# All eight gate/up rows with k outermost in a routed FFN, the inner transposes behind the last bank

## What was changed

`LAST` goes from 3 to 1: rows 0 to 6 have k outermost, and of row 7 alone each bank's completion is signalled, which is the same order. The transposes of the first inner half leave bank 3 and stand behind the first x transposes and the down bias. The down products of the tails for the first two pieces move from behind bank 1 to behind bank 3. ScalarE and VectorE convert the last down piece (NP - 1, the twelfth) ahead of the activation and no longer behind it. VectorE computes the product of the second inner half ahead of the low part of the first. TensorE waits for `up_done` before it transposes x into bank 1, which that signal says has been read.

```diff
-LAST = 3
+LAST = 1
...
                     refill(RING + 4)
+                    refill(RING + 5)
                     gated(0)
                     gated(1)
                     h_hi(0)
                     x_hi(2 * u + 2, 0)
-                    refill(NP - 1)
                     refill(NP)
...
-                    for j in range(RING + 2, RING + 5):
+                    for j in range(RING + 2, RING + 6):
                         refill(j)
                     product(0)
+                    product(1)
                     h_lo(0)
-                    product(1)
                     x_lo(2 * u + 2, 0)
-                    refill(NP - 1)
                     h_lo(1)
...
                             if b == 3:
                                 last.then_inc(mm_done, 1)
-                                if k == KT - LAST:
-                                    transpose_h(0)
                         if b < 3:
                             last.then_inc(gu_ready, 1)
-                        if b == 1 and t:
+                        if b == 3 and t:
...
                     pe.wait_ge(x_in, 32 * (u + 2))
+                    pe.wait_ge(up_done, 2 * u + 1)
                     transpose_x(0)
                     pe.wait_ge(y_gated, u + 1)
                     for c in range(2):
                         T.matmul(ps[:, BANK_DOWN + c, :], pick[:, 4 + c, :], bias[:, :], start=True, stop=False)
+                    transpose_h(0)
                     pe.wait_ge(hT_lo_done, 2 * u + 1)
                     down(KT)
                     transpose_h(1)
```

## The computation

```python
def expert_block(args):
    e, tok = args
    xb = xpad[tok]
    gu = xb @ w_gu[e] + b_gu[e]              # 1024 x 2048 weights
    g, up = jnp.split(gu, 2, axis=-1)
    g = jnp.minimum(g, SWIGLU_LIMIT)
    up = jnp.clip(up, -SWIGLU_LIMIT, SWIGLU_LIMIT)
    glu = g * jax.nn.sigmoid(g * SWIGLU_ALPHA)
    return ((up + 1.0) * glu) @ w_down[e] + b_down[e]   # 1024 x 1024 weights
```

## Where the time went without the edit

| | |
|---|---|
| median of 3 runs | 1924.49 us (1913.45 to 1929.45) |
| the profiled execution | 1914.83 us, its span 1913.2 us |
| TensorE (PE) busy | 1719.8 us, 90% of the span |
| VectorE (DVE) busy | 1334.9 us, 70% |
| ScalarE (ACT) busy | 1092.4 us, 57% |
| granted TensorE clock | 0.948 of full speed |
| memory traffic | 253 GB/s over the span |

### Its profile

The page is one execution under the profiler, slowest core; times in us unless marked ns, Lnnn a source line. Parts: engine busy times, 40 slices in busy tenths (PEclk is TensorE's granted clock), DMA queues, the critical chain, the costliest instruction groups (busy, mean ns, idle before and its releaser), DMA issues. The chain is left out here.

```text
span 1913.2 us, 28923 instructions
## 1 busy us (share of the span) xinstructions
PE 1719.8 (90%) x8557; PEld 1284.9 (67%) x8558; DVE 1334.9 (70%) x1141; ACT 1092.4 (57%) x1042; POOL 440.3 (23%) x484
## 2 busy tenths in 40 slices
PE   5989879929999999999999999899999899889892
PEld 4767668816686677788867886578566576556571
DVE  6478644457687777899878997678577677565573
ACT  5333344335575666687657765567465565554462
POOL 5232141242022212212212222212111222210121
PEclk8999979959999999999999999999999999999896
DMA  8010203266798788999988998679687678655755
GB/s 278 25 34 22 100 0 132 78 214 245 301 351 289 314 284 313 384 381 377 381 300 335 382 368 314 234 298 387 242 303 284 234 292 324 231 198 227 251 216 209
DMA packets 115402, 484.62 MB, mean 253 GB/s; under 512 B 18570, under 2 KB 30924, under 8 KB 82576
## 3 DMA queue, kind: packets, MB, share of 16 engines
q1 hardware_dynamic: 93584, 442.00, 59.5%
q0 software_dynamic: 21616, 41.25, 8.8%
q10 hardware_dynamic: 144, 0.52, 0.1%
HBM read 451.01 MB, written 32.70 MB: 253 GB/s over the span
## 5 line engine op out<-in xcount | busy, mean ns | idle before, releaser
L1367 DVE TENSOR_TENSOR w_lo<-raw_weights,w_hi 128x2048 fp32r<-128x2048 f32 x256 | 579.1, 2287 | 166.4 <-ACT w_hi L1227 165.4
L1227 ACT ACTIVATE w_hi<-raw_weights 128x2048 fp32r<-128x2048 f32 x256 | 486.6, 1911 | 236.3 <-PE ps L1498 205.0
L1496 PE MATMUL ps<-w_hi,xT 128*128 128x512 f32 x1024 | 412.9, 403 | 29.0 <-issue 17.6
L1497 PE MATMUL ps<-w_lo,xT 128*128 128x512 f32 x1024 | 402.9, 393 | 0.0
L1498 PE MATMUL ps<-w_hi,xT 128*128 128x512 f32 x1024 | 402.8, 393 | 0.0
L1367 DVE TENSOR_TENSOR w_lo<-raw_more,w_hi 128x2048 fp32r<-128x2048 f32 x128 | 291.2, 2287 | 46.9 <-ACT w_hi L1227 46.8
L1496 PEld LDWEIGHTS ps<-w_hi,xT 128*128 128x128 f32 x1024 | 194.5, 190 | 104.4 <-issue 54.6
L1227 ACT ACTIVATE w_hi<-raw_more 128x2048 fp32r<-128x2048 f32 x128 | 243.8, 1906 | 29.9 <-PE ps L1498 16.7
L1498 PEld LDWEIGHTS ps<-w_hi,xT 128*128 128x128 f32 x1024 | 194.2, 190 | 42.4
L1497 PEld LDWEIGHTS ps<-w_lo,xT 128*128 128x128 f32 x1024 | 194.9, 190 | 37.8
L1496 PE MATMUL ps<-w_hi,hT 128*128 128x512 f32 x512 | 207.8, 406 | 0.0
(11 more groups left out here) (287 smaller groups left out, 2389.0 us busy)
## 6 DMA issues: line engine op xcount, KB each, us to landing
raw_weights<-in_w_gu SPq DMA_DIRECT2D x192, 1024.0 KB
raw_more<-in_w_gu SPq DMA_DIRECT2D x64, 1024.0 KB, 6.4
raw_weights<-in_w_down SPq DMA_DIRECT2D x64, 1024.0 KB
raw_more<-in_w_down SPq DMA_DIRECT2D x64, 1024.0 KB, 12.5
rows<-in_x SPq DMA_DIRECT2D x12, 512.0 KB
w_in_sb<-in_w_in SPq DMA_DIRECT2D x12, 512.0 KB, 4.0
raw_weights<-in_w_out SPq DMA_DIRECT2D x1, 4096.0 KB, 12.9
acc_rows<-region_c SPq DMA_DIRECT2D x8, 512.0 KB
```

The lines of the kernel that those rows point to most:

```text
L1227: S.activation(w_hi[:, j % RING, :], raw(j % RING), ACT.Copy).then_inc(hi_done, 1)
L1367: V.tensor_tensor(w_lo[:, j % RING, :], raw(j % RING), w_hi[:, j % RING, :].bitcast(F32), ALU.subtract).then_inc(lo_done, 1)
L1496: T.matmul(out, hi, hi_w, start=first, stop=False)
L1497: T.matmul(out, hi, lo_w, start=False, stop=False)
```

## On the chip

Run time went up by 4.3%.

| | before | after |
|---|---|---|
| median | 1918.97 us (4 runs, 1908.47 to 1929.45) | 1997.9 us (4 runs, 1990.63 to 2006.94) |
| ratio | | 1.043, 95% interval 1.038 to 1.048 |
| span of the profiled execution | 1913.2 us | 1989.0 us |
| granted TensorE clock | 0.948 | 0.947 |

What follows compares the result with a forecast made beforehand. The prediction took the kernel to be bound by TensorE where the change acts, so only waits move. It summed 51 - 15 - 10 = +26 us to 1950 us, with a range of 1922 to 1978 us.

Steps and rivals of the forecast that it cites:

- The main cause: Ahead of the first down product: TensorE idles for the transposed half's low part, 1.6 us per unit, about 51 us.
- The step that failed: Ahead of the activation: where VectorE is behind, the moved conversion delays it and adds to the hole; nothing more counted.
- The first term: Last three gate/up rows: no longer have to be ready together, a gain of 15 us out of at most 20.0.
- The second term: Folding of tail partial sums: the moved conversion shortens the queue ahead of it, a gain of 10 us.
- The rival: Most units: VectorE's conversions set the pace, the hole takes slack, about 1905 us; chance 0.09 for faster by over 1%.

## Afterwards

### Why the prediction had the right sign and too small a size

The forecast was 1950 us (1922 to 1978), 26 us over the median then known, as the sum of one loss and two gains; measured were 1997.9 us, 79 us more than before.

**The main cause, and right:** the transposes of the first inner half moved behind all gate/up products, so TensorE idles while ScalarE copies and VectorE subtracts the transposed half. The prediction put this at 1.6 us in each of 32 units, 51 us. The kernel after shows 47.6 us in 32 waits of 1.5 us. With these transposes moved alone (and VectorE's second product put ahead of the low part, as that needs) and the rows still bank by bank, the kernel took 1970.29 us against 1915.9 us, 54 us more, with the same 47.6 us of waits. So some 50 of the 79 us are this hole. The Trainium skill, in "TensorE: Matmul & The Clock Gate", section "Part 2: What happens when you issue a matmul", says that TensorE pulls only weight loads ahead, and that its matmuls keep program order. The trace agrees: in every unit the second x transposes and the next unit's gate/up products, which do not need this half, stand behind the down products that wait for it.

**The step that failed:** the conversion of the last down piece, moved ahead of the activation. The prediction said that it delays the activation in units where VectorE is behind and adds to the hole, and then counted nothing for it. It costs about 36 us: with this conversion put back alone the kernel took 1962.28 us instead of 1997.9 us (34 us by the ratios to the kernel before, 1.0255 and 1.043), and with only VectorE's half of it put back 1960.82 us. What delays it is not a backlog of VectorE's but the landing of the piece, and that was readable from times that were there. In 15 of the 19 units without tails the last down piece is issued some 14.3 us ahead of the last gate/up product in the kernel after (before the change 14.7 to 16.0 us in 14 of them), and the third and the last down piece land a median of 12.1 us after their issue (12.5 us before the change). In 14 of them ScalarE waited for it, 35.2 us in all. The kernel before asks for it 1.4 us behind the start of the last gate/up product and never waited for it. VectorE's 2.29 us of subtraction then stands between this late piece and the clamp that frees bank 1. Instead of 3 to 4 us ahead of the last gate/up product, the clamp started up to 2.4 us behind it, and the x transposes waited 14 times, 24.2 us in all. Units with tails were spared: there the piece is issued 24 us or more ahead.

**A cost that the prediction did not have:** the clock. In 4 of the 14 units with the late clamp, TensorE was granted half clock between the last gate/up product and the first down product, and in 3 of these it lasted into the down products (13.5 us of them in all, by the records of the clock). Windows of one of them in the kernel after (us, busy us of each engine with instructions, granted clock, DMA share, GB/s):

```profile
core 0: us, PE busy (x) PEld busy (x) DVE busy (x) ACT busy (x) POOL busy (x), PEclk, DMA share, GB/s
1069.00:1071.60 2.60, 0.71 (x4) 0.25 (x2) 2.57 (x2) 0.04 (x1) 0.95 (x2) 1.00 1.02 423
1071.60:1075.50 3.90, 2.35 (x11) 1.77 (x12) 3.27 (x6) 2.61 (x4) 0.00 (x0) 0.66 1.01 404
1075.50:1079.50 4.00, 4.00 (x11) 3.11 (x10) 0.00 (x0) 0.87 (x1) 0.00 (x0) 0.50 1.02 424
1079.50:1084.00 4.50, 4.50 (x25) 3.76 (x24) 2.76 (x2) 2.59 (x3) 0.00 (x0) 0.98 0.29 118
```

TensorE was busy for 0.71 of 2.60 us and 2.35 of 3.90 us, and then did 11 matmuls in 4.00 us where it otherwise does 17 or 18. The down stretches of units without tails sum to 236.6 us; with the conversion put back they were 230.4 us. That is 6 us of the 36. Why the clock fell in these 4 units and not in the other 10 stays open. The half is 1.2 of 2.4 GHz; the same page of the Trainium skill, in "Part 1: The HAM clock gate", says that the clock gate has these two levels only, which agrees with the 0.50 and 1.00 here.

**The gains that did not come:** the prediction gave back 15 us for gate/up rows that no longer have to be ready together, out of 20.0 us of waits for low weight parts, and 10 us for a shorter queue ahead of the folding of tail sums. The first term had nothing to draw on. The 20.0 us add the waits of weight loads (11.7 us) to those of products (8.3 us), which are partly the same, and both waits of products stand ahead of the first gate/up product of a unit, none in the last three rows. After the change products waited 16.8 us in 3 such waits. Gate/up did become 5.4 us shorter once moved work is taken out, but by another way: the transposes in bank 3 had waited 4.7 us in 5 waits for the product, where the prediction saw no hole, and do so no more. The last three rows of units without tails took 151.1 us with the transposes moved and the order kept, and 150.7 us with k outermost, so the order itself gave nothing. The second term was 0 as well: the tail products waited for the folded sums 32.4 us in 5 waits before and after, and most of the 46.5 us that the prediction took for further waits (34.3 us) are the weight loads of these same 5. The fold hangs on the second x transpose, behind which the queue of conversions is the same.

The order of the rows, changed alone, took 1943.47 us against 1915.9 us, a loss of 28 us. With it banks 0 and 1 are complete only when banks 2 and 3 have one row left, and the transposes come behind the last gate/up products. Its waits of 0.6 us (18.8 us for the low part, 10.9 us for the activation) are this remaining work being too little to cover the chain.

**The rival** was that VectorE sets the pace and the hole only takes up slack. It falls with the move of the transposes alone, which cost 54 us, no less than the hole.

By the cut at the products, the kernel after is longer by 47.6 us for the hole and 29.5 us for the late clamp ("between" in the units without tails, 90.6 us against 61.1 us with the conversion put back), and by 6.2 us for the clock, and shorter by 5.4 us in gate/up: 77.9 us, where the spans differ by 75.8 us. Left over are 1.6 us between and 3.4 us in the down products, and the stretch from the last down product to the next unit moved by -7.5 us. Over the kernels run that stretch lay between 160.5 and 178.1 us with no order to it. It holds single waits of some 4 us for low weight parts, which fell in other units from kernel to kernel. What sets it was not tried.

### What to carry to other kernels

Where an engine works without holes, a result that must pass through two other engines and back has to be produced while that engine still has as much independent work as the round trip takes: here 1.5 us, which the last two rows of bank 3, the x transposes and the down bias had covered (2.1 us, from 1000.07 to 1002.20 us of the trace before). Read the round trip from the trace and subtract what will stand behind its start; that gave the times of two of the kernels run here to within 7 us (the transposes moved alone: 1967 us expected, 1970.29 us measured; k outermost alone: 1937 us and 1943.47 us). And before a conversion goes ahead of a short operation in an in-order engine, compare its data's issue and landing times with the moment at which the short operation is due, for a piece that is fetched late stops all that is behind it.

### What was not expected of the hardware

A wait of TensorE can cost more than its own length. With the activation late, 3 units had their down products begin at half clock, which added 2.2 us to the 11.7 us of one. With the transposes put ahead of the x transposes, the idle time came in one piece of up to 4.3 us, and this happened in 9 units and took 10 us. With waits of only 1.5 us in each unit (three other kernels) no down product ran at half clock. The longer waits for folded tail sums (6.2 to 7.6 us, the same before and after) came with 6.8 us or more at half clock each time.
